# Hybrid encoder block on eight cores: attention outputs turned by DMA transposes, the table products of VectorE put into the freed PSUM bank, GpSimd's product held behind them

**Profile.** The page is one execution under the profiler, slowest core; times in us unless marked ns, Lnnn a source line. Parts: engine busy times, 40 slices in busy tenths (PEclk is TensorE's granted clock), DMA queues, the critical chain, the costliest instruction groups (busy, mean ns, idle before and its releaser), DMA issues.

```text
span 1876.7 us, 30747 instructions; the slowest of 8 cores (1864.7 to 1876.7 us)
## 1 busy us (share of the span) xinstructions
PE 1790.7 (95%) x10120; PEld 901.6 (48%) x10120; DVE 843.6 (45%) x1415; ACT 674.8 (36%) x1252; POOL 450.4 (24%) x465
## 2 busy tenths in 40 slices
PE   6999888799999989999999999999999999999998
PEld 3666455445555544444444444444444444444443
DVE  5786588636666616565732222222322222222222
ACT  4754589767787760001012121211212112121111
POOL 2001688636455514242420000000000000000000
PEclk9999899999999999999999999999999999999999
DMA  9635333685445469999798131212303022130101
GB/s 239 189 115 127 65 117 98 166 186 169 146 148 168 134 147 279 255 245 275 217 190 160 65 92 37 93 34 79 79 34 101 23 98 60 46 104 25 75 1 56
DMA packets 128796, 231.62 MB, mean 123 GB/s; under 512 B 51976, under 2 KB 87364, under 8 KB 121924
## 3 DMA queue, kind: packets, MB, share of 16 engines
q1 hardware_dynamic: 90724, 160.94, 27.7%
q0 software_dynamic: 24768, 28.88, 10.9%
q10 hardware_dynamic: 13152, 39.85, 5.7%
HBM read 174.59 MB, written 76.01 MB: 134 GB/s over the span
## 4 chain that ended last, share of the span: by engine, by line
PE 85%; DMA 4%; issue 3%; DVE 2%; ACT 2%; SPq 2%; POOL 2%; DVEq 0%; ACTq 0%; POOLq 0%
PE psum L787 16%; PE psum L770 16%; PE psum L775 16%; PE psum L596 9%; PE psum L707 6%; PE psum L721 6%; PE psum L436 3%; PE psum L408 2%; PE psum L693 2%; PE psum L476 2%; PE psum L613 1%; PE psum L410 1%; DMA tabs<-arena 1%; SPq L354 1%; DMA arena<-kps 1%
## 5 line engine op out<-in xcount | busy, mean ns | idle before, releaser
L770 PE MATMUL psum<-arena 128*128 128x512 bf16 x1408 | 332.6, 379 | 1.9 <-DVE arena L1436 1.3
L775 PE MATMUL psum<-arena 128*128 128x512 bf16 x1408 | 332.6, 379 | 0.0
L1477 DVE TENSOR_TENSOR arena<-psum,arena 128x512 bf16<-128x512 f32 x176 | 121.7, 691 | 430.1 <-PE psum L775 417.6
L787 PE MATMUL psum<-arena 128*128 128x512 bf16 x1408 | 305.2, 379 | 0.0
L1029 ACT ACTIVATE arena<-psum 128x512 f32<-128x512 f32 x176 | 104.7, 596 | 434.0 <-PE psum L770 434.0
L596 PE MATMUL psum<-arena 128*128 128x512 bf16 x1024 | 232.7, 380 | 9.9 <-ACT arena L937 9.7
L770 PEld LDWEIGHTS psum<-arena 128*128 128x128 bf16 x1408 | 137.6, 98 | 168.7 <-issue 3.2
L787 PEld LDWEIGHTS psum<-arena 128*128 128x128 bf16 x1408 | 137.8, 98 | 166.1
L775 PEld LDWEIGHTS psum<-arena 128*128 128x128 bf16 x1408 | 137.8, 98 | 166.1
L1592 POOL TENSOR_SCALAR arena<-arena 128x1 f32<-128x1 f32 x64 | 12.2, 190 | 851.7 <-ACT arena L1037 516.7
L596 PEld LDWEIGHTS psum<-arena 128*128 128x128 bf16 x1024 | 99.3, 98 | 119.7 <-issue 13.6
(11 more groups left out here) (150 smaller groups left out, 2209.0 us busy)
## 6 DMA issues: line engine op xcount, KB each, us to landing
arena<-x SPq DMA_DIRECT2D x64, 512.0 KB, 7.4
arena<-x2s SPq DMA_DIRECT2D x64, 512.0 KB, 4.4
tabs<-arena SPq DMA_DIRECT2D x16, 1024.0 KB, 4.1
arena<-tabs SPq DMA_DIRECT2D x32, 512.0 KB
sgs<-arena ACTq DMA_DIRECT2D x16, 1024.0 KB, 6.2
arena<-sgs SPq DMA_DIRECT2D x16, 1024.0 KB, 11.2
x2s<-arena ACTq DMA_DIRECT2D x32, 512.0 KB, 8.7
y<-arena SPq DMA_DIRECT2D x32, 512.0 KB, 2.6
```

The lines of the kernel that those rows point to most:

```text
L770: ins = PE.matmul(bank(mo % 2), lhsT=wfg[mo // 4][:, k, ms], rhs=hh[:, k, :], start=k == 0, stop=k == 7)
L775: ins = PE.matmul(bank(2 + mo % 2), lhsT=wfu[mo // 4][:, k, ms], rhs=hh[:, k, :], start=k == 0, stop=k == 7)
L787: ins = PE.matmul(bank(4 + half), lhsT=aT[:, mo, sub * 128:(sub + 1) * 128], rhs=wfd[mo // 4][:, mo % 4, half * 512:(half + 1) * 512], sta ...
L1477: DV.tensor_tensor(out=aT[:, mo, :], in0=bank(2 + mo % 2), in1=sgf[mo % 2], op=ALU.mult).then_inc(aT_done, 1)
```

**Starting point.**

- median of the runs: 1876.46 us (1875.04 to 2205.79, 3 runs)
- the profiled execution: 1877.79 us
- its span on the slowest core (core 7): 1876.7 us; the others 1864.7 to 1875.7 us
- TensorE busy in the span: 1790.7 us, 95%
- VectorE, ScalarE, GpSimd busy: 843.6 us, 674.8 us, 450.4 us
- DMA over the span: 231.62 MB, mean 123 GB/s
- attention stage: 205.4 to 376.6 us

**Computes.**

```
h = RMSNorm(x);  q,k,v,u,g_attn,g_ssm = split(h @ w_in)
A = windowed attention(rope(q), rope(k), v, sink)     # 8 heads, 2 kv heads, |i-j| <= 128
S = s5 scan of u, forward + backward                  # 32 groups x 16 channels, 64 complex states
    y = Re(C h) + D u;  y = gelu(y);  S = y * sigmoid(y @ w_glu)
x = x + (sigmoid(g_attn) * (A @ w_attn) + sigmoid(g_ssm) * (S @ w_ssm)) @ w_out
x = x + (silu(h2 @ w_gate) * (h2 @ w_up)) @ w_down    # h2 = RMSNorm(x)
return RMSNorm(x)
```

**Modification.**

- `ao_tr` and `attnT_evac` are gone. SyncE turns each attention tile with one DMA transpose from SBUF to SBUF (`turn_ao`), after both kv heads of the tile are normalised and after the last scores that read the keys lying where `attnT` is written. `ao` has four buffers in place of two; `norm` waits for the transpose of the tile four before.
- VectorE computes the first product of every table part (`product(n)`), in place of one of four, and writes it to PSUM bank 5, which the transposes had used; `total` reads it from there. The product of part n stands at the head of iteration n - 2, and waits for the `total` of part n - 1, as there is one buffer.
- GpSimd computes only the second product; that of part n waits, besides the `total` of part n - 2, for VectorE's product of part n - 1 (`pa_done`).
- The small kernel's stores are regrouped: both groups of a block in one row, 4 stores per block in place of 9, and the diagonal correction is written over the first rows of `Kst` by VectorE, which waits for its own copy first (`kcp_done`). Its loads become one pair per block, with a semaphore of their own (`kb_in`), which only `O(g)` waits for; `S(g)` waits for the table alone.
- `wait_ge(attnT_done)` of TensorE's scan is replaced by waits for the transposes ahead of the first merge.

```diff
-        ao = [view(R4 + 6144 + i * 1024, [512]) for i in range(2)]
+        ao = [view(R4 + 6144 + i * 1024, [512]) for i in range(2)] + [view(XS_OFF + 16384 + i * 1024, [512]) for i in range(2)]
...
             eng.wait_ge(kev_done, b + 1)
             for d in range(2):
                 for kt in range(2):
-                    i0 = 8 * kt + (15 if d == 0 else 0)
-                    lo, hi = (1, 8) if (d, kt) == (0, 0) else ((0, 7) if (d, kt) == (1, 1) else (0, 8))
-                    for gi in range(2):
-                        dst = kp_d[2 * b + gi, :, i0 + lo:i0 + hi, :].rearrange("h l k -> l h k")
-                        eng.dma_start(out=dst, in_=Kst[b % 2][lo * 16:hi * 16, d, kt, gi]).then_inc(done, 16)
-            eng.dma_start(out=kp_d[2 * b:2 * b + 2, :, 15, :].rearrange("g h k -> h g k"), in_=L0[b % 2][0:16]).then_inc(done, 16)
+                    i0, w = 8 * kt + (15 if d == 0 else 0), 7 if (d, kt) == (1, 1) else 8
+                    eng.dma_start(out=kp_d[b, :, i0:i0 + w].rearrange("h l g k -> l h (g k)"),
+                                  in_=Kst[b % 2][0:w * 16, d, kt].rearrange("p g k -> p (g k)")).then_inc(done, 16)
...
-                if it >= 2 and it % 2 == 0:
-                    ao_tr(it // 2 - 1)
...
-                PE.wait_ge(tb_in[g % 4], 48 * (g // 4 + 1))
+                PE.wait_ge(tb_in[g % 4], 16 * (g // 4 + 1))
...
                 PE.wait_ge(gs_done, 2 * (g + 1))
+                PE.wait_ge(kb_in[g // 2 % 2], 32 * (g // 4 + 1))
...
-                if n >= 2 and kvh == 0:
-                    DV.wait_ge(aotr_done, n - 1)
+                if n >= 4 and kvh == 0:
+                    DV.wait_ge(aoT_in[n % 2], 16 * ((n - 4) // 2 + 1))
...
-            def product(b):
-                ka, ca, _, _, _ = table_part(b, 3)
-                DV.wait_ge(tab_done, 4 * b + 2)
-                tt(pa2[1], ka, ca, ALU.mult).then_inc(pd_done, 1)
+            pa = bank(5).rearrange("p (g s h) -> p g s h", g=2, s=16)
+
+            def product(n):
+                ka, ca, _, _, _ = table_part(n // 4, n % 4)
+                if n >= 1:
+                    DV.wait_ge(tab_done, n)
+                tt(pa, ka, ca, ALU.mult).then_inc(pa_done, 1)
...
-                tt(dst.rearrange("p g (s h) -> p g s h", s=16), pa2[n % 2], pb2[n % 2], ALU.add).then_inc(tab_done, 1)
+                tt(dst.rearrange("p g (s h) -> p g s h", s=16), pa, pb2[n % 2], ALU.add).then_inc(tab_done, 1)
...
-                DV.tensor_copy(out=Kst[b % 2].rearrange("p d k g h -> p (d k g h)"), in_=pK[:, 264:392])
+                DV.tensor_copy(out=Kst[b % 2].rearrange("p d k g h -> p (d k g h)"), in_=pK[:, 264:392]).then_inc(kcp_done, 1)
+                DV.wait_ge(kcp_done, b + 1)
...
             for it in range(len(its)):
-                if it >= 3 and it % 2 == 1:
-                    attnT_evac((it - 3) // 2)
-                if it + 2 < len(its) and it % 4 == 1:
-                    product((it + 2) // 4)
+                if it + 2 < len(its):
+                    product(it + 2)
                 recip(it)
...
                     if n >= 2:
                         PL.wait_ge(tab_done, n - 1)
-                    if p < 3:
-                        PL.tensor_tensor(out=pa2[n % 2], in0=ka, in1=ca, op=ALU.mult).then_inc(pa_done, 1)
+                        PL.wait_ge(pa_done, n)
                     PL.tensor_tensor(out=pb2[n % 2], in0=kb_, in1=cb, op=ALU.mult).then_inc(pb_done, 1)
...
+            def turn_ao(n):
+                SP.wait_ge(attn_done, 2 * n + 2)
+                SP.wait_ge(score_done, scores_through(min(2 * n + 3, 63)))
+                if n >= 2:
+                    SP.wait_ge(aoT_in[n % 2], 16 * (n // 2))
+                SP.dma_start_transpose(out=attnT[:, :, n * 128:(n + 1) * 128], in_=ao[n % 4]).then_inc(aoT_in[n % 2], 16)
...
             for b in range(16):
+                turn_ao(2 * b)
+                turn_ao(2 * b + 1)
                 store_tab(b)
...
-            for g in range(1, 4):
-                load_tab(g)
+            load_tab(1)
+            for k in range(2):
+                SP.wait_ge(kp_out[k], 64 * 7)
+            load_kp(0)
+            for g in range(2, 4):
+                load_tab(g)
+            load_kp(1)
```

More of the change, by code:

```diff
@@ L198, in build @@
         raw = [view(R4 + 24832 + i * 2048, [2, 2, 256]) for i in range(2)]
-        pa2 = [view(o, [2, 16, 16], F32) for o in (R4 + 28928, R2 + 50432)]
         pb2 = [view(R4 + 30976 + i * 2048, [2, 16, 16], F32) for i in range(2)]
         Kst = [view(R4 + 35072 + i * 256, [2, 2, 2, 16]) for i in range(2)]
-        L0 = [view(R4 + 35584 + i * 64, [2, 16]) for i in range(2)]
         Cb = view(R2 + 49408, [32, 16])
@@ L209, in build @@
         AB = [view(R2 + 49152 + i * 4096, [2, 2, 256], F32) for i in range(2)]
-        tabr = [view(R4 + i * 5120, [2560]) for i in range(4)]
+        tabr = [view(R4 + i * 4096, [2048]) for i in range(4)]
+        kpr = [view(R4 + 16384 + i * 2048, [2, 16, 2, 16]) for i in range(2)]
         Gcs = [[view(R4 + 20480 + (pp * 2 + d) * 1024, [2, 256]) for d in range(2)] for pp in range(2)]
@@ L280, in build @@
         hg_in = [sem("hg_in%d" % k) for k in range(2)]
-        tb_in = [sem("tb_in%d" % k) for k in range(4)]
+        tb_in, kb_in = [sem("tb_in%d" % k) for k in range(4)], [sem("kb_in%d" % k) for k in range(2)]
         gz_done = sem("gz_done")
@@ L365, in build, with score_bank @@
                 score_no[_it, _d] = len(score_no)
+        def score_bank(q):
+            return bank(q % 3)
         def scores_through(it):
@@ L472, in scores @@
                     q = score_no[it, d]
-                    pS = bank(q % 3)
+                    pS = score_bank(q)
                     if q >= 3:
@@ L499, in out @@
                 ins.then_inc(pv_done, 1)
-            def ao_tr(n):
-                PE.wait_ge(attn_done, 2 * n + 2)
-                if n >= 1:
-                    PE.wait_ge(attnT_done, n)
-                for k in range(4):
-                    ins = PE.transpose(bankb(5)[:, k * 128:(k + 1) * 128], ao[n % 2][:, k * 128:(k + 1) * 128], ident_b)
-                ins.then_inc(aotr_done, 1)
             def wt(b, e):
@@ L627, in O @@
                     for kt in range(2):
-                        PE.matmul(o, lhsT=X[:, kt, g, cs], rhs=T[:, 2048 + kt * 256:2304 + kt * 256], start=kt == 0, stop=False)
+                        PE.matmul(o, lhsT=X[:, kt, g, cs], rhs=kpr[g // 2 % 2][:, kt, :, g % 2, :], start=kt == 0, stop=False)
                     for d in range(2):
@@ L877, in probs @@
                         A.wait_ge(pv_done, it - 1)
-                    A.activation(out=Pt[it % 2][d + 1], in_=bank(q % 3), func=AF.Exp, scale=0.125).then_inc(P_done, 1)
+                    A.activation(out=Pt[it % 2][d + 1], in_=score_bank(q), func=AF.Exp, scale=0.125).then_inc(P_done, 1)
             def w_evac(b, e):
@@ L1388, in dve_scan @@
             DV.wait_ge(tab_out[1], 128)
[L1389 to L1390 removed]
+            DV.wait_ge(kp14_out, 64)
+            DV.wait_ge(kp_out[1], 64 * 8)
             frac(2)
```

72 lines of the change are left out of this document (33 added, 39 removed).

**Estimate beforehand.** In attention four engines wait in turn for one another, the last wait running through VectorE's late norm. Gains 10.9 + 5.5 + 2.5 + 3.5 = 22.4 off 1877.8 give 1855.4; less 1.3 to the median, 1854 us, range 1844 to 1873.

**Outcome.** Faster: a run takes 1.0% less time than it did.

The changed kernel takes 1857.78 us (median of 4 runs, 1855.36 to 1971.73); the kernel before, run beside it, 1875.75. The ratio is 0.9898 with an interval of 0.9879 to 0.9917: 19 us less, "no change" by the bound of 2%, inside the range of 1844 to 1873 and 4 us above the forecast. A ratio compares undisturbed executions alone, so a median or a highest time can lie far above what its ratio says. The profiled execution spans 1855.2 us on its slowest core, now core 5 (before: 1876.7, core 7).

What follows compares the result with a forecast made beforehand.

Steps and rivals of the forecast that it cites:

- the stall: VectorE's 8.24 us wait at 333 to 341 us for a table's store: 2.5 us gained, from 3 lost to 8.2 gained.
- the start: First attention iterations: without TensorE's transposes waiting for the norm, value matmuls come earlier, 5.5 us gained, 2 to 7 possible.
- the steady part: 14 attention blocks, each falling from 9.93 to 9.15 us: 10.9 us gained, with ends of 14 and 2.
- the seam: Passage to the scan: the second group's matmuls no longer wait for the small kernel, 3.5 us gained, 0 to 5 possible.
- VectorE's durations: Attention stage: `total` with one PSUM operand takes 0.69 us instead of 1.084, the product into PSUM 0.68.
- The first rival: GpSimd's product falls on half of VectorE's despite its wait; the steady blocks give 5 us, 12 in all: 1864, chance 0.2.
- The second: Rival: VectorE overloaded by slow `total`s and products, 11.4 us per block, slower at 1892 us; chance 0.06.
- The last wait of each block runs VectorE, transposes, scores, ScalarE: Steady attention block: ScalarE's 1.00 us wait traces to VectorE's late norm; without it ScalarE's work is 8.93 us.
- a chain of four engines with few spare buffers does not run exactly at its bound: Steady attention blocks: the period was taken as 9.15 us, above ScalarE's bound of 8.93.
- the third rival: In the attention stage, DMA transposes ahead of the table's store make every store late: slower, 1919 us; chance 0.04.
- the estimate of 5.2 us: DMA transposes in attention: four 128x128 squares one after another cost 5.2 us per tile, 10.4 a block.

Runs made afterwards that it cites:

- experiment 1: Changed kernel with VectorE's product written to SBUF instead of PSUM, GpSimd's wait kept: ratio 1.0062 to the kernel before the change.
- experiment 11: Changed kernel with four of ScalarE's six copies per block taking half their columns from block 2 on: ratio 0.9904 to the kernel before.
- Experiment 3: Changed kernel with products and sums as before the change and no GpSimd wait, keeping DMA transposes and the small kernel's new stores: ratio 0.9999 to the kernel before.
- experiment 2: Changed kernel without GpSimd's wait for VectorE's product, the product staying in PSUM: ratio 1.0028 to the kernel before the change.
- Experiment 6: Changed kernel with GpSimd's 1 MB load of w_in moved from block 13 to block 15: ratio 0.9897 to the kernel before.
- experiment 5: Changed kernel with the table's store issued ahead of its block's two transposes: ratio 0.9896 to the kernel before.
- experiment 4: Changed kernel with SyncE's two 1 MB loads after blocks 5 and 9 instead of both after 9: ratio 0.9864 to the kernel before.
- experiment 8: Changed kernel with the three loads in quarters, SyncE's behind blocks 4 to 11, GpSimd's with 13 (two), 14 and 15: ratio 0.9867 to the kernel before.
- experiment 9: Changed kernel with load quarters, at most one per block: SyncE's behind blocks 3 to 10, GpSimd's with 13, 14, 15 and after the last: ratio 0.9877.
- experiment 10: Changed kernel with scan matmuls S(g) also waiting for the small kernel: at every group ratio 1.047, at the first four groups only 0.9922.

**Why the prediction came out right, and where it was wrong.**

The time and the verdict were right, but not each step, and the small miss in time is in part luck. On the profiled cores the stall came out 9.7 us worse than taken and the start 1.1; the steady part (4.5) and the seam (2.2), both better than taken, made up some six tenths of it, and 3 us that no term holds most of the rest.

- *VectorE's durations* were right: 0.691 for `total` (0.69 taken), 0.692 for the product into PSUM (0.68 taken). GpSimd's 1.05 us fitted into the room left for it. The first rival did not come: the product's median is 0.689, its maximum 0.933. The second did not either, but experiment 1 comes near its case: it priced a VectorE of 11.4 us per block at 1892; there the block took 11.39, and 1.0062 x 1876 is 1888. That the two agree so well is luck, as the rival slowed products and `total`s to 1.16 and 1.08 us, and the run has 0.685 and 1.481. The first rival's 12 us do not follow from its own words: 5 us with the smaller ends of the other terms (2, -3 and 0) are 4, or 1872, which is still inside the range.
- *The steady part* was undersized. The step that failed: "a chain of four engines with few spare buffers does not run exactly at its bound", so 9.15 instead of 8.93. It does: 8.83 us, ScalarE without a gap, and experiment 11 shows that ScalarE sets it. That is 14 x (9.93 - 8.83) = 15.4 us in place of 10.9.
- *"The last wait of each block runs VectorE, transposes, scores, ScalarE"* read the row rightly and took too much from it. Experiment 3 removes that wait and gains nothing. The gain belongs to the shorter VectorE rows, which experiments 1 and 2 price at 31 and 24 us. Each alone is more than the change's 19, so the parts don't add up: with either one missing, one of VectorE's wide rows per part again falls on GpSimd's product.
- *The start* gave 15.86 - 11.43 = 4.4 us where 5.5 was taken.
- *The stall* had the wrong sign: 2.5 us of gain taken, with 3 of loss as its end, but the waits rose from 8.8 (8.24 and a short one) to 16.0 on the slowest core, a loss of 7.2. The step that failed is the sum of this term: loads that leave earlier, less transposes that, "0.7 us each, put some of this back". In this term the faster block has no price, and GpSimd's load of w_in does not occur. The runs show both. Experiment 6 moves GpSimd's load and the second wait moves with it. And with the three loads unchanged, the waits grow as the block gets shorter:

```
                           block, us    waits, us: mean of the cores (least to most)
experiment 1                 11.39        2.1 (1.5 to 2.8)
experiment 2                 10.69        4.7 (1.2 to 6.2)
experiment 3                 10.21        8.4 (3.5 to 11.4)
before, no DMA transposes     9.93        7.6 (6.0 to 8.8)
changed                       8.83       10.8 (4.5 to 16.0)
experiment 11                 8.31       12.2 (9.3 to 16.0)
```

- *The transposes' share in the stall* stays open. Beside the loads they land after up to 14.4 us, each waits for the one two tiles before, and the store stands behind them; that would be the third rival's mechanism, in two blocks instead of all. But the first wait stood before the change, without them, and stays when the store goes ahead of them (experiment 5). Read off between the rows of 10.21 and 8.83, a block of 9.93 with transposes would wait some 8.9 us (an estimate), so that about 1.9 of the mean core's 3.2 us are the pace and 1.3 the transposes or the new small stores. Experiments 4, 6, 8 and 9 show that the loads of 1 MB make the waits: moved or cut up, they move or shrink them.
- *The seam* gave 5.7 us where 3.5 was taken and 0 to 5 thought possible: 3.76 of wait, and for the most part of the rest the matmuls behind it, at a granted clock of 0.79 from 406.7 to 414.4 us where the changed kernel has 1.00 from 387 to 394. In the mean of the cores it is 2.8 (1493.6 - 1490.8). The reason given, that S no longer waits for the small kernel, carries at most 0.6 of it in the traced execution of experiment 10.
- In sum 15.4 + 4.4 - 7.2 + 5.7 = 18.3 us on the profiled cores, whose spans differ by 21.5. The first scores come 0.9 us earlier, and 1.2 us lie behind the third scan group, untraced. From the first scores to the gates the kernel gains 13.7 us and not 15.4 + 4.4 - 7.2 = 12.6, as the blocks behind the waits make some of them up. The mean of the spans falls by 22.6 us.

The transposes themselves are cheap in the steady part: 3.1 us at the median of all 32, for four squares of 128x128. That speaks, as the trace of before did, against the estimate of 5.2 us that came from the Trainium skill's figure of 1309 ns in "VectorE: DVE Perf Modes", section "The three transpose paths".

**What stays open.** Which of the versions with spread loads is best: their ratios, 0.9855 to 0.9877, have overlapping intervals. All lie under the changed kernel's 0.9898, but none is clear of its interval, 0.9879 to 0.9917; the nearest to it, whole loads at blocks 5, 8 and 14, reaches from 0.9828 to 0.9882. Transposes that don't wait for the one two tiles before, with more semaphores, were not tried.

**What to carry to other kernels.**

Where VectorE and GpSimd work side by side, look at which starts first and at where the operands lie: an operand in PSUM was worth 31 us here and one semaphore 24, each with the other in place. Price a wait for a transfer at the new pace and with the loads of every queue: a store that was just in time is late when the blocks get shorter. When a stage is bound by a transfer further on, a faster stage only waits there: follow a gain through the next seam before you count it.

**What was not expected of the hardware.**

- A VectorE product with both inputs in SBUF takes 0.69 us alone and 1.51 when GpSimd's product of 1.06 us starts 0.10 us ahead of it; a sum takes 1.57 at 0.03 us. GpSimd's product, which is first there, is not stretched (1.058 and 1.062 us on average). In experiment 3, where either may be first, GpSimd's second product averages 1.293.
- VectorE writes 128x512 float32 values to PSUM as fast as to SBUF: 0.692 and 0.685 us.
- A DMA transpose of 128x512 takes 1.2 us to issue, but up to 4.87 us in the blocks with the loads.
